# Another order of three engines' work in the stick-breaking pairs

**Profiler page.** The page is one execution under the profiler, slowest core; times in us unless marked ns, Lnnn a source line. Parts: engine busy times, 40 slices in busy tenths (PEclk is TensorE's granted clock), DMA queues, the critical chain, the costliest instruction groups (busy, mean ns, idle before and its releaser), DMA issues. The chain is left out here.

```text
span 500.5 us, 7803 instructions; the slowest of 8 cores (494.4 to 500.5 us)
## 1 busy us (share of the span) xinstructions
PE 467.1 (93%) x3086; PEld 411.6 (82%) x3086; DVE 284.8 (57%) x497; ACT 238.6 (48%) x406; POOL 45.8 (9%) x24
## 2 busy tenths in 40 slices
PE   2998999989897899999999999999999999999995
PEld 1877778878786678799988687898989999999994
DVE  2792344877777768423245363664322386667665
ACT  4850347666565867414145453535303355444453
POOL 1590001010101300101002020000000000000000
PEclk9999999989899999999999999999999999999999
DMA  8853011422020220304005335285399999999991
GB/s 233 269 175 115 2 44 42 151 64 84 1 84 1 86 83 1 85 1 143 28 0 157 96 111 142 70 203 187 119 287 279 329 314 333 323 318 315 321 312 45
DMA packets 21764, 74.47 MB, mean 149 GB/s; under 512 B 2352, under 2 KB 3776, under 8 KB 21728
## 3 DMA queue, kind: packets, MB, share of 16 engines
q1 hardware_dynamic: 20400, 69.45, 44.1%
q10 hardware_dynamic: 1328, 4.52, 3.7%
HBM read 73.40 MB, written 0.56 MB: 148 GB/s over the span
## 5 line engine op out<-in xcount | busy, mean ns | idle before, releaser
L371 POOL TENSOR_TENSOR ring_l<-raw,ring_h 128x1024 fp32r<-128x1024 f32 x10 | 24.2, 2420 | 236.9 <-ACT ring_h L866 236.9
L420 PE MATMUL project<-x_split,ring_h 128*128 128x512 f32 x112 | 45.8, 409 | 0.0
L422 PE MATMUL project<-x_split,ring_l 128*128 128x512 f32 x112 | 44.0, 393 | 0.0
L421 PE MATMUL project<-x_split,ring_h 128*128 128x512 f32 x112 | 43.9, 392 | 0.0
L383 PE MATMUL project<-own_x_scaled,raw 128*128 128x130 f32 x336 | 40.9, 278 | 0.0
L388 PE MATMUL project<-ring_h,x_split 128*128 128x256 f32 (+1 forms) x128 | 38.7, 302 | 1.8 <-DVE ring_l L1235 0.9
L383 PEld LDWEIGHTS project<-own_x_scaled,raw 128*128 128x128 f32 x336 | 39.8, 194 | 0.1
L383 PEld LDWEIGHTS scores<-token_scale,raw 128*128 128x128 f32 x336 | 39.2, 190 | 0.7
L383 PE MATMUL scores<-token_scale,raw 128*128 128x130 f32 x336 | 39.7, 274 | 0.0
L390 PE MATMUL project<-ring_h,x_split 128*128 128x256 f32 (+1 forms) x128 | 37.7, 295 | 0.0
L389 PE MATMUL project<-ring_l,x_split 128*128 128x256 f32 (+1 forms) x128 | 37.7, 295 | 0.0
(11 more groups left out here) (241 smaller groups left out, 1046.7 us busy)
## 6 DMA issues: line engine op xcount, KB each, us to landing
raw<-in_wall SPq DMA_DIRECT2D x105, 512.0 KB, 6.6
attn_out<-in_wall SPq DMA_DIRECT2D x9, 512.0 KB, 7.7
raw<-in_xt SPq DMA_DIRECT2D x8, 512.0 KB, 6.7
cum<-neg_cum_forget ACTq DMA_DIRECT2D x8, 512.0 KB, 4.7
cum<-in_wall SPq DMA_DIRECT2D x8, 512.0 KB, 7.3
prob<-in_xt SPq DMA_DIRECT2D x1, 520.0 KB, 9.4
out<-attn_out ACTq DMA_DIRECT2D x1, 256.0 KB, 2.4
out<-attn_out SPq DMA_DIRECT2D x1, 256.0 KB, 2.1
```

The source lines that it names most:

```text
L371: pool.tensor_tensor(lo, raw[RAW[i]], hi.bitcast(F32), ALU.subtract).then_inc(low_g, 1)
L420: pe.matmul(pjb[c], hi[:, kt, :], xh, start=kt == 0, stop=False)
L421: pe.matmul(pjb[c], hi[:, kt, :], xl, start=False, stop=False)
L422: mm = pe.matmul(pjb[c], lo[:, kt, :], xh, start=False, stop=kt == KT - 1)
```

**Starting point.**

- median of the runs: 502.31 us
- span of the profiled execution, slowest core (core 4): 500.5 us
- time of the fastest run: 501.96 us
- TensorE busy: 467.1 us (93%)
- VectorE busy: 284.8 us (57%)
- ScalarE busy: 238.6 us (48%)
- TensorE before the weighted values, waiting for the turned weights' low part, 85 to 175 us: 7.2 us in 4 waits, longest 2.4 us
- granted clock, 105.6 to 118.2, 118.2 to 130.2, 130.2 to 142.0 us: 0.86, 1.00, 0.86

**Computes.**

```python
h = rms_norm(x, g_mix)
proj = h @ w_in          # q, k, v of 8 stick-breaking and 8 forgetting heads, forget logits, gates
...
def stick_breaking_attention(q, k, v):     # per head, 64 wide, strictly causal
    z = jnp.einsum("bhqd,bhkd->bhqk", qb, kp) * scale
    log_fail = jnp.where(strict, jax.nn.log_sigmoid(-z), 0.0)
    after = lax.cumsum(log_fail, axis=3, reverse=True) - log_fail
    w = jnp.where(strict, jnp.exp(jax.nn.log_sigmoid(z) + after), 0.0)
    return jnp.einsum("bhqk,bhkd->bhqd", w, vp)
...
mixed = gates[:, :, 0] * (y_sb @ w_o_sb) + gates[:, :, 1] * (y_fx @ w_o_fox)
x = x + mixed @ w_out
h = rms_norm(x, g_ffn)
u = causal_depthwise_conv(h @ w_up, conv_w, conv_b)
x = x + (silu(u_gate) * u_val) @ w_down
```

**Change tried.** TensorE: six instead of four of the second half's eight steps come before the first head's turn, and the query products stand before the first head's values and the second head's turn instead of behind them. ScalarE: the next weight's high part and the first head's turned weights stand before the second head's last exponential. VectorE: the keys' first half is staged between the heads' sums; the first head's turned weights and the second half's staging come before the low part of the keys' first half; the queries are staged before `head_out(a)` and `turn_out(b)`.

```diff
 # TensorE
-                keys(p, 1, range(4))
+                keys(p, 1, range(6))
                 if p:
                     turn(a)
-                keys(p, 1, range(4, KT))
+                keys(p, 1, range(6, KT))
+                pe.wait_ge(k_staged, 2 * p + 1)
+                queries(FX, p)
                 if p:
                     values(a)
                     turn(b)
-                pe.wait_ge(k_staged, 2 * p + 1)
-                queries(FX, p)
 # ScalarE
                 sb_end(a)
                 k_out(p, 0)
+                high_through("k", p + 1)
+                turn_out(a)
                 sb_end(b)
-                turn_out(a)
-                high_through("k", p + 1)
                 k_out(p, 1)
 # VectorE
                 sb_sum(a)
                 sb_log(a)
+                k_full(p, 0)
                 if p > 1:
                     head_out(a - 1)
                 sb_sum(b)
                 sb_log(b)
-                k_full(p, 0)
-                k_out(p, 0)
                 turn_out(a)
                 k_full(p, 1)
+                k_out(p, 0)
                 k_out(p, 1)
+                q_full(FX, p)
                 head_out(a)
                 turn_out(b)
-                q_full(FX, p)
```

**Estimate beforehand.** The prediction took TensorE and VectorE to share the pairs' period, VectorE deciding the gain, and the rest to be TensorE-bound. It took 1.2 us a pair, 3.6 us in all, off the kernel's time: 498.5 us, range 495.0 to 502.5.

**After the run.** The kernel now needs 1.4% less time.

The changed kernel took 496.17 us (median of four executions) against 502.13 us before. The ratio is 0.9859, with a 95% interval of 0.9828 to 0.9889, so some 5.6 to 8.6 us are gone. One execution of each kernel was slow (558.0 and 558.73 us, with a granted clock near 0.81 on one die after the change); the medians count it and the ratio leaves it out.

What follows compares the result with a forecast made beforehand.

Steps and rivals of the forecast that it cites:

- 3.6 us out of the pairs: Loop's three pairs: 1.2 us gained in each, 3.6 us in all, kept by the TensorE-bound rest.
- the query products go into TensorE's idle time before the first values: TensorE, each pair: query products (2.03 us) fill the 2.32 us idle before the first head's values; no work is removed.
- The bound of about 2 us a pair: TensorE, each pair: with no work removed, its gain from the filled wait is at most about 2 us.
- VectorE decides what is left: Each pair: of TensorE's at most about 2 us, VectorE's chain decides how much gain remains.
- VectorE's chain of work up to the second staging: VectorE, second pair: staging ends at 124.7, second head's log 130.2, turned weights 131.5, second staging 132.2.
- The term for the two key splits: VectorE after the second staging: two splits of at most 1.86 us each end by 135.9 instead of 136.92.
- The term from the last split to the second head's values: After VectorE's last split: 2.0 us plus about 0.3 us query staging, so values start near 138.2 instead of 138.94.
- 137.5: Second pair: start of the second head's values in us if the key splits are shorter, instead of 138.2.
- The rival that the forecast named: Pairs: VectorE's new stall and two shorter TensorE waits lengthen each by 0.7 us, giving 504.5 us; no separate chance given.
- The rest of the kernel kept what the pairs gave: Outside the pairs: the TensorE-bound rest keeps the whole 3.6 us gained.

**Why the prediction was right, and where its gain was too small.**

Main cause: VectorE, though in the second pair it was busy for 18.0 of 24.5 us and TensorE for 22.1, set the period of the pairs by its waits for ScalarE, and the new order of these two engines takes the waits off. With their order alone the three pairs of the loop (the mean of the eight cores, each in one profiled execution) took 66.37 to 66.40 us, against 72.48 us before and 66.09 us with all of the change. The whole kernel then ran at 0.9857 of before (0.9787 to 0.9926), the changed kernel's ratio being 0.9859. With TensorE's order alone the pairs took 72.32 us. Some 1.0 us of the 6.39 us is the granted clock, which no longer fell once the waits were short.

The forecast was 498.5 us, with a range of 495.0 to 502.5 us; measured were 496.17 us. It had 3.6 us out of the pairs, 1.2 us from each; the pairs gave 6.39 us. Point by point:

- That the query products go into TensorE's idle time before the first values, and that no work is removed: so it came, but it is worth little. With that move alone the idle time stood again before the scores (2.17 us), and the pairs were 0.16 us shorter. The bound of about 2 us a pair that was drawn from this one wait was passed in the first pair, which gave 3.0 us.
- That VectorE decides what is left: right, and shown twice. Staging the keys' first half late again, all else changed, cost 4.62 us in the pairs; splitting that half early again cost 13.9 us.
- VectorE's waits of 1.34 us for ScalarE, two in each pair, are the main cause, and the forecast did not name them. It let the two key splits follow the second staging with no wait and did not work out when ScalarE would be done. That this came true is partly luck: with the staging put back late, VectorE waited 2.91 us for ScalarE.
- VectorE's chain of work up to the second staging: right to about 0.1 us. Shifted to the times of the kernel before (TensorE's turn began 1.79 us earlier, 114.67 against 116.46), the staging should end at 124.7, the second head's log at 130.2 and the second staging at 132.2; measured were 124.7, 130.3 and 132.1.
- The term for the two key splits, at most 1.86 us each, was too large by 0.9 us: the two took 2.80 us in one run. With splits of 1.39 us, as the earlier one took before the change, the forecast's own terms give 137.3 for the values, where it wrote 137.5. The 1.86 us held a delay of 0.47 us that the new order avoids.
- The term from the last split to the second head's values, 2.0 us plus 0.3 us, was too large by 0.6 us: it took 1.72 us (133.15 to 134.87). The 2.0 us were read off a stretch in which TensorE was still busy with the scores, behind products that ran at a lower clock, so they were TensorE's time and not VectorE's. On a core whose clock held, the same stretch of the kernel before took 1.51 us (136.85 to 138.36).
- The clock was left out of the sum, although the table ahead of it showed 0.86 in two stretches. With the idle time filled by repeated query products, and no order changed, the pairs got 1.04 us shorter on average; in the changed kernel the clock stood at 1.00 throughout the pairs. The values from which the forecast counted its gain stood 22.48 us into their turn, and 21.51 us on a core whose clock held, so about 1 us of low clock was in its starting point.
- One pair was taken for all three. The first has no earlier head to finish and hardly waits for the keys (0.33 us instead of 1.40 us); it gave 3.0 us, the others 1.8 and 1.6 us.

What the forecast lacked, 2.8 us, adds up as follows. The clock is 1.0 us. On the three cores whose clock held before the change, the first pair gave 2.74 us, 1.5 us more than the 1.2 us, and the second and third 1.31 us each, 0.2 us more together. That 1.2 us lies so near 1.31 us is partly luck: the two terms that were too large, 1.5 us together, made up for the low clock in the starting point.

The rival that the forecast named, that VectorE's new stall and two shorter waits of TensorE make each pair 0.7 us longer, came in part: the stall was 1.40 us, and TensorE waited 1.08 us before the scores and 0.39 us before the second values. The waits for ScalarE that went were worth more.

So TensorE's gain was bounded by VectorE's chain, as forecast, and what was off are sizes: the last two terms of the pair's sum, the first pair, and the clock that was not in it. The rest of the kernel kept what the pairs gave, also as forecast: 6.39 us in the pairs, 5.96 us between the medians.

**What to carry to other kernels.**

An engine far from busy can set the period of a loop: add up the chain that goes through it with its waits, and move work of its own that is ready into each wait, here the staging that sets the next engine going and a split that covers the other's. Filling the busiest engine's idle time moves the wait to the next place where it needs the same result. Before a duration between two rows goes into a sum, look which engine was busy in it.

**What the runs showed of the hardware.**

In three places an operation of VectorE or GpSimd took longer when it met one of the other. First the subtraction of GpSimd (POOL in the rows), then the scan of VectorE that began just before it and the subtraction after the scan, in the changed kernel (core 3):

```profile
125.39 4.08 POOL L371 TENSOR_TENSOR ring_l<-raw,ring_h 128x1024 fp32r<-128x1024 f32 x1 [18.24 <-ACT ring_h L866]
```

```profile
124.98 2.29 DVE L1296 TENSOR_TENSOR_SCAN prob<-prob 128x1024 f32<-128x1024 f32 x1
127.31 1.22 DVE L1302 TENSOR_TENSOR prob<-scores,prob 128x1024 f32<-128x1024 f32 x1
```

The same subtraction took 2.36 us in the kernel before, where it had begun before the second key split of VectorE (core 4):

```profile
133.31 2.36 POOL L371 TENSOR_TENSOR ring_l<-raw,ring_h 128x1024 fp32r<-128x1024 f32 x1 [22.29 <-ACT ring_h L866]
```

That split began at 135.06 under it and took 1.86 us instead of 1.39 us. In the changed kernel with VectorE's split of the keys' first half put back to right behind its staging, a small add that takes 0.29 us elsewhere took 1.91 us under GpSimd's subtraction and ended 0.16 us after it (133.22 and 133.06). Each time the one that began later was late, and the scan's end (127.27) plus 2.36 us gives 129.63, near the subtraction's end at 129.47. The Trainium skill, page "SBUF — State Buffer", section "SBUF: two separate sides", says that a VectorE operation with two inputs in SBUF and a GpSimd operation that reads SBUF lock each other out of a shared port, and that the one that starts first keeps it for the whole instruction. The traces agree: the scan, the split and the add each read both inputs from SBUF. VectorE's subtraction at 127.31, which reads one input from PSUM, took 1.22 us under GpSimd's, as long as in the kernel before without it. No run changed GpSimd's place alone, so the 0.47 us a pair that the second split no longer loses is read from the rows and not isolated.

TensorE's granted clock fell from 1.00, its higher level of 2.4 GHz, after idle stretches of 1.7 to 2.4 us in some pairs and not in others. Before the change the stretches ahead of the first values were 1.84 to 2.40 us, and the three pairs took 71.42 to 71.48 us on three cores, where it held, and 72.08 to 73.51 us on five. With the keys' first half staged late again, a wait of 1.80 us before the scores was followed by a fall on four cores: on core 1 the second head's values took 2.04 us instead of 1.31 us. With that half split early again, one of 1.70 us was: on core 4 the granted clock was 1.00 through that wait and 0.50, the lower level of 1.2 GHz, from 112.0 to 114.0 us. After idle stretches of 1.1 us, in the changed kernel, it held through the three pairs on all eight cores.
